# Weight units laid out contiguously in the device's memory, in the order of loading

**Trace summary.** One profiled execution on the slowest core, in us unless ns is written; L12 is line 12 of the kernel. 1 busy time (PEld: TensorE's weight loads), 2 busy tenths in 40 slices (PEclk: granted clock), 3 DMA queues, 4 the chain that ended last, 5 costly groups with the idle time before them and its releaser, 6 DMA issues.

```text
span 526.7 us, 8818 instructions; the slowest of 8 cores (520.1 to 526.7 us)
## 1 busy us (share of the span) xinstructions
PE 478.5 (91%) x3224; PEld 428.2 (81%) x3224; DVE 335.1 (64%) x488; ACT 239.9 (46%) x334; POOL 93.3 (18%) x84
## 2 busy tenths in 40 slices
PE   0797489799999999999999999998999999989777
PEld 0775369688989888989999999996888888879767
DVE  1477997577776799778485757475654212486864
ACT  2576834734425453364073544265332202557651
POOL 0200420000000000000459772324000000034230
PEclk9998689989999999999999999999999999989898
DMA  7999328845544645457505050500225052877950
GB/s 219 308 273 272 102 70 246 234 126 182 153 137 129 193 121 160 125 183 215 160 2 161 1 161 1 161 0 2 67 94 161 18 162 81 247 230 206 266 169 21
DMA packets 80697, 76.60 MB, mean 145 GB/s; under 512 B 1360, under 2 KB 79632, under 8 KB 80656
## 3 DMA queue, kind: packets, MB, share of 16 engines
q1 hardware_dynamic: 80656, 76.05, 48.3%
HBM read 75.79 MB, written 0.26 MB: 144 GB/s over the span
## 4 chain that ended last, share of the span: by engine, by line
PE 69%; DVE 10%; DMA 6%; issue 5%; ACT 4%; SPq 3%; POOL 1%; DVEq 0%; ACTq 0%; POOLq 0%
PE PS L434 14%; PE PS L435 14%; PE PS L436 14%; PE PS L447 5%; PE PS L448 5%; DMA wraw_more<-w_mod 5%; DVE wsplit L1086 3%; SPq L414 3%; PE PS L515 3%; PE PS L499 2%; ACT wsplit L808 2%; PE PS L716 2%; PE PS L579 2%; PE PS L531 2%; PE PS L578 2%
## 5 line engine op out<-in xcount | busy, mean ns | idle before, releaser
L1086 DVE TENSOR_TENSOR wsplit<-wraw,wsplit 128x2048 fp32r<-128x2048 f32 (+1 forms) x57 | 114.9, 2024 | 43.8 <-ACT wsplit L808 42.8
L808 ACT ACTIVATE wsplit<-wraw 128x2048 fp32r<-128x2048 f32 (+1 forms) x58 | 97.3, 1679 | 16.4 <-DMA wraw<-w_in 9.6
L434 PE MATMUL PS<-hT,wsplit 128*128 128x512 f32 (+1 forms) x192 | 71.3, 372 | 6.8 <-DVE wsplit L1086 6.5
L435 PE MATMUL PS<-hT,wsplit 128*128 128x512 f32 (+1 forms) x192 | 69.7, 363 | 0.0
L436 PE MATMUL PS<-hT,wsplit 128*128 128x512 f32 (+1 forms) x192 | 69.5, 362 | 0.0
L434 PE MATMUL PS<-wsplit,hT 128*128 128x256 f32 x192 | 55.3, 288 | 0.0
L436 PE MATMUL PS<-wsplit,hT 128*128 128x256 f32 x192 | 54.3, 283 | 0.0
L435 PE MATMUL PS<-wsplit,hT 128*128 128x256 f32 x192 | 54.3, 283 | 0.0
L447 PE MATMUL PS<-wsplit,hown 128*128 128x256 f32 x192 | 47.2, 285 | 3.2 <-DVE wsplit L1086 3.2
L434 PEld LDWEIGHTS PS<-hT,wsplit 128*128 128x128 f32 x192 | 37.3, 194 | 13.3 <-issue 8.2
L448 PE MATMUL PS<-wsplit,hown 128*128 128x256 f32 x192 | 46.1, 280 | 0.0
(11 more groups left out here) (253 smaller groups left out, 1045.0 us busy)
## 6 DMA issues: line engine op xcount, KB each, us to landing
wraw<-w_in SPq DMA_DIRECT2D x35, 1024.0 KB, 6.5
wraw<-w_mod SPq DMA_DIRECT2D x10, 1024.0 KB, 10.0
wraw<-w_f SPq DMA_DIRECT2D x8, 512.0 KB, 4.3
wraw<-w_b SPq DMA_DIRECT2D x8, 512.0 KB, 4.2
xt<-tokens SPq DMA_DIRECT2D x3, 1024.0 KB, 12.3
wraw<-w_br_hgrn SPq DMA_DIRECT2D x3, 1024.0 KB, 7.4
wraw<-w_br_attn SPq DMA_DIRECT2D x3, 1024.0 KB, 6.4
wraw<-w_out SPq DMA_DIRECT2D x3, 1024.0 KB, 7.4
```

The costliest lines, as they stand in the source:

```text
L434: mm(dst, xh, yh, start=first, stop=False)
L435: mm(dst, xh, yl, start=False, stop=False)
L808: f(split_buffer(m)[:, 0, :, 0:w], wraw[RAW[n]][:, :, 0:w], ACT.Copy).then_inc(hi_ready, 1)
L1086: v.tensor_tensor(s[:, 1, :, 0:w], wraw[RAW[n]][:, :, 0:w], s[:, 0, :, 0:w].bitcast(F32), ALU.subtract).then_inc(lo_dve, 1)
```

**Old kernel.**

- median of 3 runs: 524.6 us (524.22 to 524.68)
- profiled execution, its own time: 528.24 us
- its span, slowest core (core 0): 526.7 us
- spans of the 8 cores: 520.1 to 526.7 us
- TensorE busy (matmul): 478.5 us, 91%
- VectorE, ScalarE, GpSimd busy: 335.1, 239.9, 93.3 us
- DMA queue of the loads: 80656 packets, 76.05 MB, 48.3% of 16 engines' span
- packets by size: 79632 of all 80697 under 2 KB

**Computes.**

```python
mod = silu(c) @ w_mod + b_mod                 # shift, scale, gate; likewise mod_c from c_ctx
h  = rms(x, gain) * (1 + scale) + shift       # 512 latent tokens, D = 1024
hc = rms(ctx, gain) * (1 + scale_c) + shift_c # 256 context tokens
# w_in, 1024 x 11264, holds the columns of k, v, i, f, b, q, hq, zA, zH, gA, gH
o_a = diff_attention(q(h), concat(k(hc), k(h)), concat(v(hc), v(h)), lam)
o_h = hgrn2_bidir(silu(hq(h)), f, b, i, from the state that the context leaves)
ya = rms(o_a) * (1 - lam_init) * silu(h @ zA)
yh = rms(o_h) * silu(h @ zH)
y = (sigmoid(h @ gA) * (ya @ w_br_attn) + sigmoid(h @ gH) * (yh @ w_br_hgrn)) @ w_out
x = x + gate * y
```

**Modification.** The host hands the weights over in another layout: each unit is one block of 128 partitions, with the 8 KB (gate units 4 KB) of a partition side by side, and blocks stand in the order of loading. One load then reads a contiguous block and writes one contiguous stretch per partition. A gate unit, which took the first 128 of each 256 columns of its buffer, now fills the first 4 KB of it densely, and both splits read it there. Order, buffers, waits and arithmetic on the chip stay as they were.

```diff
+GATES = ("f", "b")
+PACKED = [n for n, (m, u) in enumerate(UNITS) if m not in GATES]
...
         def unit_source(n):
+
             what, u = UNITS[n]
-            if what in ("f", "b"):
-                m, c0, w = a["w_" + what], u * P, P
-            elif what == "mod":
-                m, c0, w = a["w_mod"], u * UC, UC
-            elif what == "gv":
-                m, c0, w = a["w_mod"], 2 * D + u * UC, UC
-            elif what in ("wbh", "wba", "wo"):
-                m, c0, w = a[{"wbh": "w_br_hgrn", "wba": "w_br_attn", "wo": "w_out"}[what]], u * UC, UC
-            else:
-                m, c0, w = a["w_in"], COL[what] + u * UC, UC
-            return m[:, c0:c0 + w].rearrange("(k p) c -> p k c", p=P), w
+            return a["w_" + what][u] if what in GATES else a["w_units"][PACKED.index(n)]
+
+        def raw_unit(n):
+
+            flat = wraw[RAW[n]][:].rearrange("p k c -> p (k c)")
+            if UNITS[n][0] in GATES:
+                flat = flat[:, 0:KB * P]
+            return flat.rearrange("p (k c) -> p k c", k=KB)
...
-                src, w = unit_source(n)
-                sp.dma_start(wraw[RAW[n]][:, :, 0:w], src).then_inc(raw_in[RAW[n]], 16)
+                sp.dma_start(raw_unit(n).rearrange("p k c -> p (k c)"), unit_source(n)).then_inc(raw_in[RAW[n]], 16)
...
-                f(split_buffer(m)[:, 0, :, 0:w], wraw[RAW[n]][:, :, 0:w], ACT.Copy).then_inc(hi_ready, 1)
+                f(split_buffer(m)[:, 0, :, 0:w], raw_unit(n), ACT.Copy).then_inc(hi_ready, 1)
...
-                v.tensor_tensor(s[:, 1, :, 0:w], wraw[RAW[n]][:, :, 0:w], s[:, 0, :, 0:w].bitcast(F32),
+                v.tensor_tensor(s[:, 1, :, 0:w], raw_unit(n), s[:, 0, :, 0:w].bitcast(F32),
                                 ALU.subtract).then_inc(lo_dve, 1)
...
-         "tokens": dram("tokens", [T, D]), "x_own": dram("x_own", [P, KB, TOK]), "w_mod": dram("w_mod", [D, 3 * D]),
-         "w_in": dram("w_in", [D, 11 * D]), "w_f": dram("w_f", [D, D]), "w_b": dram("w_b", [D, D]),
-         "w_br_attn": dram("w_br_attn", [D, D]), "w_br_hgrn": dram("w_br_hgrn", [D, D]), "w_out": dram("w_out", [D, D])}
+         "tokens": dram("tokens", [T, D]), "x_own": dram("x_own", [P, KB, TOK]), "w_units": dram("w_units", [len(PACKED), P, KB * UC]),
+         "w_f": dram("w_f", [HEADS, P, KB * P]), "w_b": dram("w_b", [HEADS, P, KB * P])}
...
-    weights = {"w_mod": np.ascontiguousarray(np.asarray(w_mod)[0]), "w_in": np.ascontiguousarray(w_in),
-               "w_br_attn": np.ascontiguousarray(np.asarray(w_br_attn)[0]),
-               "w_br_hgrn": np.ascontiguousarray(np.asarray(w_br_hgrn)[0]),
-               "w_out": np.ascontiguousarray(np.asarray(w_out)[0])}
+    sources = {"mod": (np.asarray(w_mod)[0], 0), "gv": (np.asarray(w_mod)[0], 2 * D),
+               "wbh": (np.asarray(w_br_hgrn)[0], 0), "wba": (np.asarray(w_br_attn)[0], 0),
+               "wo": (np.asarray(w_out)[0], 0)}
+
+    def packed(m, c0, w):
+
+        return m[:, c0:c0 + w].reshape(KB, P, w).transpose(1, 0, 2).reshape(P, KB * w)
+
+    weights = {"w_units": np.stack([packed(sources.get(m, (w_in,))[0], (sources[m][1] if m in sources else COL[m]) + u * UC,
+                                           UC) for m, u in (UNITS[n] for n in PACKED)])}
...
+    gates = {t: np.stack([packed(wb if t else wf, h * P, P) for h in range(HEADS)]) for t in (False, True)}
...
-                        "w_f": np.ascontiguousarray(wb if turned else wf),
-                        "w_b": np.ascontiguousarray(wf if turned else wb), **weights})
+                        "w_f": gates[turned],
+                        "w_b": gates[not turned], **weights})
```

**Effect.** New time over old: 0.9956, so close to no change.

The kernel takes 521.93 us (median of 5 runs, 521.75 to 522.94) where it took 524.6 us: a ratio of 0.9956, 95% interval 0.994 to 0.9972, so 1.5 to 3.1 us less. The profiled execution took 521.75 us; its slowest core is core 3, with a span of 520.2 us.

What follows compares the result with a forecast made beforehand. The prediction took the first 48 us to be bound by loading the w_mod weights. From 524.6 us it took 4.0 for faster loads, added 1 given back and took 1 at the gate products: 520.6 us, between 515.5 and 524.5.

Steps and rivals of the forecast that it cites:

- 4.0 were forecast: First 48 us: w_mod units landing sooner save 4.0 us, all on the path, before 1 given back and 1 more gained.
- The first 48 us are bound by the loads of w_mod, and the eighth ends them.: Kernel start: eight w_mod units follow one another through the queue; modulation can finish only when the eighth lands at 48.29 us.
- 320 GB/s instead of 269.: w_mod loads in the first 48 us: expected rate with 8 KB stretches; four units take 13.1 us instead of 15.6.
- 1.5 us from the first four units and 2.5 us from the last four.: w_mod loads: last four units 2.5 us less; first four, partly overlapping the tokens, some 1.5 us less.
- 1 us given back, because the splits stand closer behind the loads.: w_mod stretch: an estimated 1 us lost again as splits on ScalarE and VectorE follow the loads more closely.
- 1 us more at the start of the gate products.: Start of gate products: chain waits 7.60 us from a gate unit's issue; landing some 1 us earlier saves about 1 us.
- The rate might be set by the memory that eight cores read at once.: Rival, w_mod loads: packets not the limit, last unit lands 1 to 2 us later, 526 us; chance 0.08 for slower.

**Why the prediction was right, and which of its terms were not.**

**The main cause.** The kernel is faster because the eight w_mod units, which its first 48 us wait for, come in packets of 8 KB instead of 1 KB, and so at 343 GB/s instead of 271 to 296. With these eight units packed alone the kernel took 523.51 us beside 526.8 (ratio 0.9926); with all units packed but these, 527.31 beside 526.8 (1.0005). It is the size of the piece and not where it lies: contiguous units in pieces of 1 KB took 526.89 us (1.0009), in pieces of 2 KB 525.64 us beside 527.26 (0.9968), in pieces of 8 KB 523.61 (0.9916). No other mark of the packets on the time could be measured, though all loads together occupy the DMA engines for 221 us instead of 254.

**The forecast was 520.6 us, with 515.5 to 524.5 as the range; measured were 521.93.** The direction and the mechanism were right. The first timing gave 2.3 us by its ratio (2.7 by the medians), the second 4.4 us (0.9916 of 527.26); 4.0 were forecast.

- *The first 48 us are bound by the loads of w_mod, and the eighth ends them.* Right. From the eighth unit's split to the first gate's copy it takes 24.6 us on the median core in every trace, before and after, so what the eighth unit gains is passed on whole: it is taken up at 43.20 instead of 47.29 us, 4.1 us sooner, and the first gate is copied at 67.75 instead of 71.86. In a second pair of traces it was 43.53 against 46.92 us, 3.4 sooner.
- *320 GB/s instead of 269.* The direction was right, the size short on the first units: 343 GB/s from the first to the fourth. The 340 GB/s that the token rows of 4 KB had shown at the same DMA share turned out the better estimate; the forecast had lowered them. That a gate unit, with as many packets as a full one, landed sooner had been read as most of the cost going by bytes. Single loads did not answer the question: after the change their median is still 6.5 us.
- *1.5 us from the first four units and 2.5 us from the last four.* The split was wrong, or at least not stable: 3.0 and 1.1 us in the first pair of traces, 1.6 and 1.8 us in the second. That the two halves add up to about the 4.0 us forecast (4.1 and 3.4) is in part luck, as they erred in opposite directions. The last four gained less than their rate would give: from the fourth to the eighth it took 13.5 us in both traces after the change, where four units at 343 GB/s would take 12.2. The step from the fourth to the fifth gained nothing (3.9 us before, 4.1 to 4.2 after), while the three from the fifth to the eighth took 9.1 and 9.3 us instead of 10.3 and 10.9. The fifth unit can go out only when VectorE has split the first, on the slowest core at 26.4 us before and after: the first unit stands behind the tokens and came hardly sooner (taken up at 20.57 and 21.00 us on the median core, against 21.03 and 21.10), and on both slowest cores VectorE takes it at 24.12 us, after token work. So the DMA engines, which had been full, wait: from 30 to 34 us they are busy for 63% on the core that ended last and for 85 and 94% on the median core. ScalarE copies tokens between the fourth and the fifth unit as well, and how much either costs was not tried apart.
- *1 us given back, because the splits stand closer behind the loads.* The size was about right, the reason not. On the median core VectorE starts on the fourth unit 0.1 us after ScalarE is done with it, before and after; only on the core that ended last is it 0.9 us after the change. What is given back is the 1.3 us by which the last four units stay behind their rate, most of it ahead of the fifth.
- *1 us more at the start of the gate products.* The wait was there and is gone, the gain in time was not seen. In two traces of the kernel before, 7 of 16 cores have a load on their chain of waits near the first gate products and take 30.4 to 31.7 us from the first gate's copy to the SiLU of hq, where 30.1 is the time without such a wait; after the change none of 16 has. But with all units but w_mod packed, where none of 8 has either, the time did not move (1.0005, interval 0.9986 to 1.0024, which leaves room for 0.7 us at most). The term took one core's wait of 7.60 us for the whole kernel's.
- *The rate might be set by the memory that eight cores read at once.* Not at 270 to 300 GB/s, since larger packets pass that. Whether it is so at 340, where the token rows of 4 KB and the packets of 8 KB both stand, no run here shows. The Trainium skill (HBM Reference, "Specifications (TRN2)") gives about 358 GB/s per core where both cores of a pair stream; the 325 GB/s of the median core from 34 to 38 us after the change (252 to 373 over the eight cores) are not at odds with that, but no run here loads on one core alone.

The Trainium skill (DMA: Bandwidth & Descriptors, "Why small descriptors are slow (HBM only)") names a fixed overhead of about three cycles per packet beside one cycle for 32 bytes. By that, pieces of 1 KB would lose an estimated 9% (3 to 32 cycles) and pieces of 8 KB 1%, so the change would bring some 8% in rate. The measurement decides: 16 to 27% on the first units (343 against 296 and 271 GB/s), and 15% over all busy time (344 against 299). The Trainium skill (DMA: Bandwidth & Descriptors, "Specifications") sets 512 bytes as the least transfer for the full rate; here 1 KB is too small for it, with 271 to 296 GB/s against 343.

What stays open: the first pair of traces ends 6.5 us apart (526.7 and 520.2 us, each its slowest core), the times 2.7. The profiled execution of before, with 528.24 us, was a long one for its kernel; after about 100 us the median core takes 421.4 and 421.9 us to its end in the two traces of before, 420.4 and 420.9 after, so nothing is given back later. Why the two timings of the change gave 2.3 and 4.4 us, with intervals that only touch (1.5 to 3.1 and 3.2 to 5.7 us), is not known. Nor was it tried apart that, with 1 KB pieces, SyncE is held up in issuing (the fourth unit goes out at 18.18 to 21.28 us instead of 5.53 to 6.29); while it was held up the DMA engines were fully busy (shares of 0.94 to 1.03 from 3 to 22 us), which speaks against a cost of its own.

**What to carry to other kernels.**

Lay a load out so that each partition's bytes are one long stretch, but expect time from it only where the chain of waits lies on that load: here eight of 76 units carried everything, and the relief of the other 68 was worth nothing measurable. Look at the length of the stretch, not at whether the block as a whole is contiguous: 1 KB pieces of a contiguous megabyte ran as slowly (276 GB/s) as 1 KB pieces scattered over the matrix (271 and 296). When loads get faster, look next at who frees their buffers.

**What the runs showed of the hardware that was not expected.**

- DMA engines that are shown as fully busy are not at their highest rate: from 34 to 38 us the slowest core moved 278 GB/s at a share of 1.04 before, 344 at 0.96 after. The share counts the time of packets, not bytes.
- The gain from 1 to 2 KB was smaller than that from 2 to 8 KB: 10 us of DMA time for 38912 packets fewer, then 23 us for 29184 fewer (one trace of the kernel in pieces of 2 KB).
- An issue of a load on SyncE takes 328 ns where the pieces are one stretch and 368 ns where they were eight (medians).
